# Two weight tiles of the second block: loaded behind the last gather and multiplied unsplit for the first token tile

## The edit

The loads of `hyt[0]` and `hyt[1]` are held until the loop is over, `hyt[0]` until row 254 has landed; `fetch_k2` moves behind them, ahead of `hyt[2]`. `finish(0)` also keeps an unrounded copy of its transposed result (`keep_turned`, into `XR`, a free part of BIG). With it token tile 0 is multiplied by the two tiles as they land, in plain 32-bit matmuls (`raw_value`); the second half of the second tile's product lies behind `finish(1)`. The splits of `hyt[0]` and `hyt[1]` come behind `finish(1)`, and their `lo` waits for the raw product, since it overwrites the tile. The table of Ln and Exp for `finish(1)` is loaded ahead of its squares. In `finish`, both scales come ahead of the first transposes.

```diff
@@ tiles
-        hyt[2].load_after = ((ROW[in_buf[255]], ("row", 255)),)
+        hyt[0].load_after = ((ROW[in_buf[254]], ("row", 254)),)
@@ class Order
-                self.behind, self.held, self.held_split = collections.deque(), hyt[2].index, set()
+                self.behind, self.held, self.held_split = collections.deque(), hyt[0].index, set()
@@ def finish(t, u)
                 for n, c in enumerate(cs):
                     do.finish_scale(t, n, c)
-                    turn(bank(), X[:, t, :], t, n, ("ready", "fin", t, n), ("xt", "fin", t))
+                for n in range(2):
+                    u = bank()
+                    do.turn_pe(u, X[:, t, :], t, n, ("ready", "fin", t, n), ("xt", "fin", t))
+                    if t == 0:
+                        do.keep_turned(u, n)
+                    do.turn_parts(u, t, n, ("xt", "fin", t), None)
                     yield
@@ the loop over slots
                         do.note("choices done")
-                        do.fetch_k2()
...
-                if s >= SLOTS - 2:
-                    split_piece(hyt[0])
-            for _ in range(2):
-                split_piece(hyt[0])
@@ behind the loop
             o.held = None
+            load_next()
+            load_next()
+            do.fetch_k2()
             load_on()
             fin = finish(1, sums[1])
-            for _ in range(2):
-                next(fin)
-                split_piece(hyt[1])
-                split_piece(hyt[1])
-            first_v = []
-            for i in range(2):
-                first_v.append(bank())
-                do.tm(hyt[i], 0, first_v[i], (("xt", "fin", 0),))
+            raw_u = [bank(), bank()]
+            o.filling.update(u[0] for u in raw_u)
+            do.raw_value(hyt[0], raw_u[0], range(0, 8))
+            do.raw_value(hyt[1], raw_u[1], range(0, 4))
             for _ in fin:
                 pass
+            do.raw_value(hyt[1], raw_u[1], range(4, 8))
+            o.filling.clear()
+            o.held_split.add(ffn_tiles[0][0][0, 0].index)
+            for t in tiles[hyt[0].index:]:
+                later_split(t)
+            tick(4)
+            for i in range(2):
+                do.put_value(hyt[i], 0, V[:, 0, halves(i)], raw_u[i])
             t_xt = (("xt", "fin", 0), ("xt", "fin", 1))
             for i in range(2):
-                do.put_value(hyt[i], 0, V[:, 0, halves(i)], first_v[i])
-            o.held_split.add(ffn_tiles[0][0][0, 0].index)
-            for t in tiles[hyt[2].index:]:
-                later_split(t)
-            for i in range(2):
                 u = bank()
-                do.tm(hyt[i], 1, u, (("xt", "fin", 1),))
+                do.tm(take(hyt[i]), 1, u, (("xt", "fin", 1),))
                 close_tile(hyt[i])
                 do.put_value(hyt[i], 1, V[:, 1, halves(i)], u)
                 tick(4)
@@ TensorE
+            def raw_value(tile, u, ks):
+                pe.wait_ge(TILE[tile.s], ("tile", tile.index))
+                for n in range(2):
+                    pe.wait_ge(SE, ("turned kept", n))
+                if ks[0] == 0:
+                    freed(u)
+                for k in ks:
+                    if k < 7:
+                        e.matmul(PS[u[0]][:, :], XR[:, k, :], tile.w[:, k, :], start=k == 0, stop=False)
+                    else:
+                        e.matmul(PS[u[0]][:, :], XR[:, k, :], tile.w[:, k, :], start=False, stop=True).then_inc(
+                            *TE.up(("tm", tile.index, 0), ("raw", tile.index)))
@@ ScalarE
+            def keep_turned(u, n):
+                act.wait_ge(TE, ("turned", *u))
+                act.wait_ge(VE, "choices done")
+                e.activation(XR[:, 4 * n:4 * n + 4, :], pair(PS[u[0]][:, :], 4), ACT.Copy).then_inc(
+                    *SE.up(("turned kept", n), ("free", *u)))
@@ VectorE, split
+                dve.wait_ge(TE, ("raw", tile.index))
```

More of the change, by code:

```diff
@@ L264, in build @@
         c64, s64, c128, s128 = (K2[:, 256 + i * 256:512 + i * 256] for i in range(4))
+        XR = BIG[:, 4096:5120].rearrange("p (k t) -> p k t", k=8)
         QD, KD = BIG[:, 0:2048].rearrange("p (h t) -> p h t", t=256), KF
@@ L1666, in tensor @@
             do.late_product, do.up = late_product, up
+            def raw_value(tile, u, ks):
[10 more added lines that the diff above has]
+                            *TE.up(("tm", tile.index, 0), ("raw", tile.index)))
+            do.raw_value = raw_value
             def rope_turn(name, c, i, u):
@@ L1788, in rsqrt_first @@
             def rsqrt_first(key, y, v, scale, eps, after):
-                if key in (("fin", 0), ("fin", 1)):
+                if key == ("fin", 0):
                     tables()
@@ L1980, in up @@
                 e.activation(DG[s % NDG], ident, ACT.Copy, scale=acts[:, s:s + 1]).then_inc(*SE.up(("diagonal", s)))
+            def keep_turned(u, n):
[3 more added lines that the diff above has]
+                    *SE.up(("turned kept", n), ("free", *u)))
+            do.keep_turned = keep_turned
             def finish_add(t, n, u):
                 c = halves(n)
+                if (t, n) == (1, 0):
+                    tables()
                 act.wait_ge(VE, ("finish in", t, n))
```

## The computation

```python
# end of the first block: each token picks 128 of 16384 experts (8 heads, 16 each)
u   = expert_down[eb]                                   # [t, 8, 16, 1024]
act = gelu(einsum('td,thkd->thk', xb, u)) * gates
x   = x + gt2 * einsum('thk,thkd->td', act, expert_up[eb])
x   = rms_norm(x, g_final)
# start of the second block
h = x @ hy_w_in                                         # [1024, 3072]: queries, keys, values
```

## Baseline

| | |
|---|---|
| median of 3 runs | 1595.13 us (1594.52 to 1597.05) |
| the profiled execution | 1597.95 us; its span 1596.1 us |
| granted TensorE clock, mean | 0.959 of full |
| busy share of the span | PE 85%, DVE 67%, ACT 33%, POOL 24% |
| moved | 433.18 MB, of which the gathers (queue q0) 268.45 MB |
| page's chain that ended last | PE 57%, DMA 20%, DVE 16%, ACT 5% |

### One profiled run, no edit

One profiled execution on the slowest core, in us unless ns is written; L12 is line 12 of the kernel. 1 busy time (PEld: TensorE's weight loads), 2 busy tenths in 40 slices (PEclk: granted clock), 3 DMA queues, 4 the chain that ended last, 5 costly groups with the idle time before them and its releaser, 6 DMA issues.

```text
span 1596.1 us, 17337 instructions
## 1 busy us (share of the span) xinstructions
PE 1361.7 (85%) x6370; PEld 961.5 (60%) x6370; DVE 1072.0 (67%) x2001; ACT 530.6 (33%) x1028; POOL 385.6 (24%) x335
## 2 busy tenths in 40 slices
PE   5999879796998587776877779978999989899997
PEld 5887555354654232222322249867899778788996
DVE  6577478668588678886555556557665678777654
ACT  1443135332131112213111143534444255444430
POOL 1000023343354245453433301100111033001110
PEclk9899999899999799998999999989999999999999
DMA  9557369999799999999899945216565534265540
GB/s 365 218 211 252 117 251 379 373 384 407 298 422 418 413 413 422 420 422 413 361 422 421 422 169 212 93 40 233 168 209 173 200 106 157 82 216 180 206 163 27
DMA packets 116661, 433.18 MB, mean 271 GB/s; under 512 B 6864, under 2 KB 7120, under 8 KB 83552
## 3 DMA queue, kind: packets, MB, share of 16 engines
q0 software_dynamic: 36864, 268.45, 41.4%
q1 hardware_dynamic: 79424, 162.51, 28.6%
q10 hardware_dynamic: 288, 1.11, 0.2%
HBM read 431.00 MB, written 1.05 MB: 271 GB/s over the span
## 4 chain that ended last, share of the span: by engine, by line
PE 57%; DMA 20%; DVE 16%; ACT 5%; issue 2%; another core or an unknown queue 1%; POOL 0%; SPq 0%; DVEq 0%; ACTq 0%; POOLq 0%
PE PS L1447 32%; DMA EB<-in_experts,EI 14%; PE PS L1662 7%; PE PS L1663 6%; PE PS L1430 4%; PE PS L1432 3%; DMA W<-in_w_ada 3%; DVE EB L2490 3%; DVE WL L2158 3%; DMA W<-in_w_query 2%; PE PS L1443 1%; PE PS L1507 1%; ACT BIG L1980 1%; PE PS L1490 1%; DVE LNV L2190 1%
## 5 line engine op out<-in xcount | busy, mean ns | idle before, releaser
L2768 POOL DMA_INDIRECT EB<-in_experts,EI x256 | 294.9, 1152 | 554.4 <-PE PS L1663 381.5
L1662 PE MATMUL PS<-EB,BIG 128*128 128x512 f32 x512 | 284.9, 639 | 135.3 <-ACT BIG L1980 135.1
L2490 DVE CUSTOM_DVE_ANT_0 EB<-EB,Y 128x1024 f32<-128x1024 f32 x256 | 312.7, 1223 | 110.9 <-DMA EB<-in_experts,EI 110.5
L2158 DVE TENSOR_TENSOR WL<-W,WH 128x1024 fp32r<-128x1024 f32 x216 | 279.9, 1346 | 95.5 <-ACT WH L1804 95.1
L1663 PE MATMUL PS<-EB,BIG 128*128 128x512 f32 x512 | 271.3, 613 | 0.0
L1662 PEld LDWEIGHTS PS<-EB,BIG 128*128 128x128 f32 x512 | 92.5, 199 | 274.1 <-ACT BIG L1980 204.0
L1804 ACT ACTIVATE WH<-W 128x1024 fp32r<-128x1024 f32 x216 | 213.3, 1047 | 79.3 <-PE PS L1443 72.7
L1447 PE MATMUL PS<-XH,WH 128*128 128x256 f32 x736 | 212.2, 288 | 3.8 <-DVE WL L2158 3.1
L1447 PE MATMUL PS<-XL,WH 128*128 128x256 f32 x736 | 207.6, 282 | 0.0
L1447 PE MATMUL PS<-XH,WL 128*128 128x256 f32 x644 | 181.8, 282 | 0.0
L1663 PEld LDWEIGHTS PS<-EB,BIG 128*128 128x128 f32 x512 | 101.7, 199 | 130.6 <-issue 130.6
(11 more groups left out here) (341 smaller groups left out, 1816.9 us busy)
## 6 DMA issues: line engine op xcount, KB each, us to landing
W<-in_ffn_w SPq DMA_DIRECT2D x32, 2048.0 KB, 8.7
W<-in_w_ada SPq DMA_DIRECT2D x12, 2048.0 KB, 12.8
W<-in_w_in SPq DMA_DIRECT2D x6, 2048.0 KB, 13.8
W<-in_hy_w_in SPq DMA_DIRECT2D x6, 2048.0 KB, 11.7
W<-in_gla_w_in SPq DMA_DIRECT2D x6, 2048.0 KB, 7.9
W<-in_w_out SPq DMA_DIRECT2D x2, 2048.0 KB, 8.8
W<-in_w_query SPq DMA_DIRECT2D x2, 2048.0 KB, 19.9
W<-in_w_query SPq DMA_DIRECT2D x4, 1024.0 KB, 6.6
```

Source lines behind the costliest of these rows:

```text
L1662: e.matmul(PS[u[0][0]][:, :], DG[i], rows_up[:, 1024:1536], start=start, stop=stop)
L2158: e.tensor_tensor(tile.lo[:, k, :], tile.w[:, k, :], tile.hi[:, k, :].bitcast(F32), ALU.subtract).then_inc(*VE.up(("lo", tile.index, n)))
L2490: e.tensor_tensor_reduce(out=u, in0=u, in1=Y[:, s // 128, :], scale=1.0, scalar=0.0, op0=ALU.mult, op1=ALU.add, accum_out=dots[:, s:s + 1] ...
L2768: e.indirect_dma_start(out=EBUF[i], out_offset=None, in_=A["experts"][:, :], in_offset=bass.IndirectOffsetOnAxis(ap=EI[:, t, j:j + 1], axi ...
```

## A guess before measuring

The prediction took full DMA engines (bytes) to bound the gather stretches. Gathers -12.2 us (-10.0 + 0.5 - 2.7), kept copy 0, closing +1.3 gave -10.9 us: 1595.1 to 1584.2 us, range 1582 to 1587 (0.60).

## On the chip

Change in run time: -0.51%.

| | before | with the change |
|---|---|---|
| first measurement, medians | 1597.07 us (8 runs, 1594.52 to 1599.19) | 1589.47 us (8 runs, 1582.17 to 1591.74) |
| ratio, 95% interval | | 0.9949 (0.9931 to 0.9967) |
| second measurement | 1600.89 us (9 runs) | 1587.01 us (5 runs), 0.9922 (0.9909 to 0.9936) |
| profiled execution, its span | 1597.95, 1596.1 us | 1590.88, 1589.0 us |

The change is faster by 0.5% in the first measurement (8.1 us by the ratio) and by 0.8% in the second (12.5 us); -10.9 had been forecast, and both intervals hold it (5.3 to 11.0 us, 10.2 to 14.6 us). Single runs of one kernel spread over 5 to 10 us, so neither measurement alone fixes the size, and the stretches are read from the traces.

A forecast was written before the change was run, and what follows sets the result against it.

The forecast's parts named there:

- The bound: Gather stretches, 551 to 757 and 770 to 924 us: DMA engines full, so 1 MB less is 2.4 us less.
- The bytes of the two tiles: Gather stage: holding back the loads of `hyt[0]` and `hyt[1]`, 2 x 2.10 MB, saves 10.0 us, less 0.5 us idle.
- the idle behind the stall: DMA engines after the stall before 560.64 us: would idle for about 0.5 us, bounds 0 and 3 us.
- Tables: Moving `fetch_k2` and `lam` (1.11 and 0.13 MB) out of full DMA engines saves 2.7 us, bounds 0 and 3.0.
- rival 1: Choosing of experts: VectorE takes over and gives only 8 of the 12.2 us; time 1588.4 us; chance 0.20.
- The kept copy: `finish(0)`: two added ScalarE copies (+1.2 us) against the new order (-1.6 us); taken as 0, bounds -0.4 and +1.2.
- The closing: Behind the last gather to the end of the first block of `hyt[2]`: 1.3 us longer, bounds -3 and +4.
- From there on all is as before.: After the first block of `hyt[2]`: the rest of the kernel stays unchanged, 0 us.
- 2 (the closing a gain): Behind the last gather: closing 2 to 3 us shorter than before, not longer; time 1580.5 us; chance 0.14.
- 3: Gather stage: no change, gathers held by something other than bytes; only the closing counts; 1596.4 us; chance 0.03.
- 4, the half clock: TensorE from the transposes to the first block's end: clock falls to 1.2 GHz, kernel slower, 1601.5 us; chance 0.03.
- wrong if the DMA share falls below 0.97 in the choosing stretch: Sign against the forecast: DMA share under 0.97 while experts are chosen, where full engines were expected.

## Looking back

### Why the prediction was right

**The number.** 1584.2 us had been forecast, with 1582 to 1587 as its own range and 1580.5 to 1589.5 for 8 in 10. The first measurement, 1589.47, lies outside the first and inside the second by 0.03 us: that is luck. Of the 5.3 us that it is off, 1.9 are the kernel before, whose median was 1595.13 us in 3 runs and 1597.07 in 8; 3.3 are the gain, 7.6 us between the medians in place of 10.9. What was right is the mechanism and, in the traces, the size of the two main terms together.

**The bound.** Right. With nothing held, the rest of the change costs 2.5 us; holding the loads brings the last gather 12 us forward.

**The bytes of the two tiles**, -10.0 + 0.5 = -9.5 us. Measured -7.3 to -8.4 at slot 172 in the ten profiles with both tiles held: 1 to 2 us less. The step that was mis-sized is the idle behind the stall, "about 0.5 us", bounds 0 and 3: the share gives 3.6 us. The wait for the first gather was the right thing to price, and the guess of 1.5 us from issue to first bytes was near (561.26 to about 563 us). What was wrong is the backlog. The prediction counted four gathers and `g_final` as whole at 551 us, 4.7 MB, because they had not landed; from 551 to 563 us only 3.8 MB were moved (9 us at 401 GB/s, 3 at 66), so the engines ran dry at about 560 us and not at 562.

The rest of the account at slot 172 is in the bytes of the two traces. From the issue of slot 104's gather to that of slot 172, before moved 80.6 MB in 193.1 us (417 GB/s), the change 75.6 MB in 185.4 us (408 GB/s). The 5.0 MB less are worth 12.0 us, the lower rate costs 4.0: 8.0, measured 7.7. Of the 5.0 MB, 4.2 are the two tiles; 0.8 are gathers (71.9 against 71.1 MB) that in the change are issued but still to be moved. By the issue of slot 255's gather both have moved the same 157.4 MB of gathers, and the change 5.5 MB less in all.

**Tables**, -2.7 us, bounds 0 and 3.0. Too small: from slot 172 to 192 the profiles with the tables behind the gathers gain 4.3 to 5.2 us, the two with a held tile and the tables in the loop 2.3 and 0.2. The part that the sum lacks is the transition, which it took as unchanged: before, the DMA engines idled there for 13 x (1.01 - 0.63) = 4.9 us, with the change for 16 x (1.01 - 0.91) = 1.6. With the new order in `finish(0)` but no load moved the step is only 0.2 us, so the order didn't do it. That the gathers still to be moved at slot 172 fill the gap fits the bytes above; no run tests it alone. By the last gather the tables' move is worth 3.2 and 4.8 us in the two pairs of profiles. That the first two terms come to 12.0 and 12.1 us at the last gather against 12.2 forecast is thus partly two errors that cancel: 3 us of idle time more behind the stall, 3 us less in the transition. This too is luck.

That rival 1's limit is VectorE isn't shown: it still waits 12.3 us for gathers.

**The kept copy**, 0: right (0.2 us with nothing held).

**The closing**, +1.3 us, bounds -3 and +4. In the second profile it is 42.9 against 41.8 us: +1.1 (+1.0 by the same count of matmuls). Measured from the last dot product, forecast and second profile: raw product of token tile 0 done 13.7 and 12.8 us; first `hi` begun 19.1 and 17.8; product with token tile 1 begun 23.6 and 22.1; it ended 29.2 and 28.0; next begun 31.2 and 30.0; it ended 36.8 and 35.8; first block ended 43.1 and 42.9. All is about 1.2 us ahead, 0.9 of it because the tile landed with the last `up` and not behind it; the last block gives 1.0 of it back, at half clock. Both pauses of 2 us were there, released by L2188, and the bank's 1.6 us. Removing them by two moves of order gave 8 us in the profile; in the time 5.3 us for one of the moves on the same chip, and 7 for both by the means of the ratios (0.9893 against 0.9936). So they were the price. The baseline of this term also holds a piece at half clock, 1.4 us in the product that took 7.02 us; the sum took the 41.8 us as they were, and the change's own such piece cost 1.0 us.

**The first profile** has +2.7 in the closing instead, and 0.8 us between last gather and last dot product: the row of slot 254 came 3.2 us after its predecessor, TensorE paused 2.0 us, and the pairs behind ran at half clock (+1.7 us). None of it came again in the second. So -8.3 us is an execution with two mishaps; -12.1 + 1.1 = -11.0 is the change in the other, next to the -10.9 of the sum. With one profile of before, and 1 to 2 us between such profiles, the closeness means little.

**"From there on all is as before."** Nearly: from that block's end to the span's end before takes 628.9 us, the change 630.1 and 630.4. The waits are the same, the clock in them is not. Windows of before, and of the change's second profile at the same place:

```profile
1047.00:1087.00 40.00, 33.63 (x148) 26.72 (x149) 25.67 (x39) 11.96 (x18) 0.00 (x0) 0.92 0.29 98
```

```profile
1034.00:1074.00 40.00, 33.28 (x140) 26.10 (x139) 24.16 (x35) 11.54 (x16) 0.00 (x0) 0.85 0.25 85
```

That takes 1.3 us off. 11.0 - 1.3 = 9.7 us lies between the two measurements, 8.1 and 12.5. In the kernel with held loads and nothing unsplit this stretch takes as long as before. Why the clock differs there isn't shown.

**The rivals.** 1 (VectorE takes over) fell: the last gather gained 12 us, not 8, though its 1588.4 us is nearer to the first median than the 1584.2 of the forecast. 2 (the closing a gain) fell for the change itself and came true with two moves of order. 3 fell. 4, the half clock, appeared in single pieces, never from the transposes to the block's end. The row that the prediction set against it, full rate at 942.36 us behind a pause of 2.52 us, is right, but 9 us later before has 0.53. In both profiles of the change it was the first block of `hyt[2]` (17 matmuls in 3.82 and 3.85 us). The second product took 7.16 us instead of 5.60 in the kernel with the tables in the loop, behind the same pause of 2.0 us that in the change's two profiles was followed by 5.60 and 5.55. Its chain:

```profile
943.06 1.23 DVE WL L2188
...
944.42 7.16 PE PS L1450 x23
```

The sign "wrong if the DMA share falls below 0.97 in the choosing stretch" came true in part: it fell to 0.93 in 551 to 592 us, and this was the mis-sized term; behind 592 us it stayed at 1.01.

The Trainium skill, "TensorE: Matmul & The Clock Gate", part 1, says that the array's clock is throttled by default and that activity releases it. These rows agree in part. All five kernels with the splits ahead had a granted clock of 1.00 from the last `up` to the end of that block, though TensorE waited 3.4 us for a tile in one of them and 2.3 and 1.6 us in another; all the others, before too, had a piece at half clock, but which piece, and whether behind a given pause, was not the same in all.

### What to carry to other kernels

Where a stretch is bound by bytes, a load that can wait is worth its bytes, but only as long as a backlog covers each stall in it: test with half the dose, and count a backlog by the bytes still to be moved, not by the transfers that haven't landed. Loads that are moved behind the stretch turn an order that was harmless into the bound: go through every engine's order there once more and put what frees a bank, and what the next product needs, ahead of what nobody waits for. A wait that releases such a load is chosen by when its user is ready: one slot earlier cost the last gather nothing here and saved 3.6 us of the closing in the profiles.

### What the runs showed of the hardware

- Executions of one program part ways early: at slot 64 (404.3 us before) the twelve other profiles stand 5 us earlier to 1 us later, with the same instructions up to there. Part of it is there at the first gather (211.27 us before, 207.71 to 211.80 in the others); from there to slot 64 they move by 4.3 us one way to 1.5 us the other, in a stretch where gathers and weight loads share nearly full DMA engines (share 0.95 before). What makes the difference isn't shown.
- A gather that found the DMA engines idle behind the stall had its bytes moving about 2 us after its issue (561.26 to 563 us), and landed after 5.6 us; among full engines the gathers of the earlier trace rows landed after 13.2 and 17.8 us.
- The same pause does not always get the same clock: 0.92 and 0.85 of full over 40 us with the same waits, and 7.16 or 5.60 us for the same product.
- A load issued with one slot of gathers still in flight did not delay them: 13.67 and 13.69 us from the last gather's issue to its use.
